# First mixer of a two-block transformer: each gate product in three parts between the steps of a dilated-attention unit, the branch sums alone in three weight chunks

**Trace summary.** The page is one execution under the profiler, slowest core; times in us unless marked ns, Lnnn a source line. Parts: engine busy times, 40 slices in busy tenths (PEclk is TensorE's granted clock), DMA queues, the critical chain, the costliest instruction groups (busy, mean ns, idle before and its releaser), DMA issues.

```text
span 3231.4 us, 32832 instructions
## 1 busy us (share of the span) xinstructions
PE 3050.5 (94%) x13526; PEld 2451.0 (76%) x13526; DVE 1122.9 (35%) x1951; ACT 1047.2 (32%) x1358; POOL 1275.3 (39%) x956
## 2 busy tenths in 40 slices
PE   7999988988899999998999988999999999989998
PEld 5888856765688778886788867787877867768886
DVE  6354035734322221103322036666661141142201
ACT  3222133214323332223322134454442243332322
POOL 2454423322007534454444433344325434444443
PEclk9999998889789999999999989999999999999999
DMA  6554211111004322221222221121212222212222
GB/s 250 196 189 187 93 62 61 66 40 39 21 14 143 104 78 92 99 97 65 99 98 92 104 73 68 66 79 66 79 53 92 92 91 92 92 66 97 99 92 91
DMA packets 42566, 296.75 MB, mean 92 GB/s; under 512 B 4657, under 2 KB 6961, under 8 KB 9522
## 3 DMA queue, kind: packets, MB, share of 16 engines
q1 hardware_dynamic: 37184, 263.47, 22.9%
q10 hardware_dynamic: 5234, 31.20, 2.5%
HBM read 292.55 MB, written 2.10 MB: 91 GB/s over the span
## 4 chain that ended last, share of the span: by engine, by line
PE 86%; DVE 7%; ACT 3%; issue 2%; DMA 1%; POOL 1%; ACTq 0%; SPq 0%; DVEq 0%
PE PS L208 23%; PE PS L210 23%; PE PS L209 23%; PE PS L1495 2%; PE PS L1349 1%; DVE TR L355 1%; PE PS L1320 1%; ACT WHI L181 1%; PE PS L1184 1%; PE PS L452 1%; PE PS L1512 1%; POOL WLO L194 1%; PE PS L2079 1%; DVE X L360 1%; PE PS L854 1%
## 5 line engine op out<-in xcount | busy, mean ns | idle before, releaser
L194 POOL TENSOR_TENSOR WLO<-RAW,WHI 128x512 fp32r<-128x512 f32 x952 | 1275.1, 1371 | 1929.3 <-ACT WHI L181 1929.2
L208 PE MATMUL PS<-AHI,WHI 128*128 128x512 f32 x2328 | 934.4, 401 | 47.2 <-DVE ALO L364 18.5
L209 PE MATMUL PS<-ALO,WHI 128*128 128x512 f32 x2328 | 914.9, 393 | 0.0
L210 PE MATMUL PS<-AHI,WLO 128*128 128x512 f32 x2328 | 914.8, 393 | 0.0
L181 ACT ACTIVATE WHI<-RAW 128x2048 fp32r<-128x2048 f32 x238 | 454.9, 1912 | 533.0 <-DMA RAW<-in_weights 509.4
L208 PEld LDWEIGHTS PS<-AHI,WHI 128*128 128x128 f32 x2328 | 442.9, 190 | 151.4 <-issue 42.2
L209 PEld LDWEIGHTS PS<-ALO,WHI 128*128 128x128 f32 x2328 | 443.3, 190 | 95.4 <-issue 5.8
L210 PEld LDWEIGHTS PS<-AHI,WLO 128*128 128x128 f32 x2328 | 442.2, 190 | 94.9
L208 PE MATMUL PS<-HHI,WHI 128*128 128x512 f32 x704 | 274.0, 389 | 0.3 <-DVE MOD L460 0.3
L210 PE MATMUL PS<-HHI,WLO 128*128 128x512 f32 x704 | 273.9, 389 | 0.0
L209 PE MATMUL PS<-HLO,WHI 128*128 128x512 f32 x704 | 273.9, 389 | 0.0
(11 more groups left out here) (376 smaller groups left out, 3707.1 us busy)
## 6 DMA issues: line engine op xcount, KB each, us to landing
RAW<-in_weights SPq DMA_DIRECT2D x238, 1024.0 KB, 4.8
MW<-in_w_mod ACTq DMA_DIRECT2D x10, 2560.0 KB, 9.9
MWF<-in_w_mod SPq DMA_DIRECT2D x8, 1024.0 KB, 15.3
MW<-in_w_mod SPq DMA_DIRECT2D x1, 2560.0 KB, 29.1
X<-in_xT SPq DMA_DIRECT2D x1, 2048.0 KB, 14.3
out_xT<-X ACTq DMA_DIRECT2D x8, 256.0 KB, 2.0
MEMT<-in_memT ACTq DMA_DIRECT2D x1, 1024.0 KB, 5.2
MASKB<-in_consts ACTq DMA_DIRECT2D x1, 576.0 KB, 3.8
```

The lines of the kernel that those rows point to most:

```text
L194: m = pool.tensor_tensor(WLO[:, n % SLOTS, cols], RAW[:, n % SLOTS, cols], WHI[:, n % SLOTS, cols].bitcast(F32), ALU.subtract)
L208: pe.matmul(out, WHI[:, slot, cols], hi, start=first, stop=False)
L209: pe.matmul(out, WHI[:, slot, cols], lo, start=False, stop=False)
L210: return pe.matmul(out, WLO[:, slot, cols], hi, start=False, stop=last)
```

**Timings so far.**

- time, median of 3 runs: 3232.71 us (3229.76 to 3235.28)
- time of the profiled execution: 3233.09 us
- span of the profiled execution: 3231.4 us
- TensorE (PE) busy: 3050.5 us, 94%
- chain that ended last, share of PE: 86%
- VectorE, ScalarE, GpSimd busy: 35%, 32%, 39%
- mean granted TensorE clock: 0.957 of full speed
- VectorE product of a branch sum and its gate (line 739), mean of one: 686 ns
- weight chunks made into high parts (line 181): 238

**Computes.**

```python
def hybrid_mixer(u, pos, w_in, g_cq, g_ckv, w_uq, w_uk, w_uv, w_iq, w_up_a, w_up_b, w_o):
    proj = u @ w_in
    ...
    c_q, c_kv, k_rope, k_idx, w_idx, qkv_b, gates = jnp.split(proj, splits, axis=-1)
    ...
    o_a = dsa_branch(c_q, c_kv, k_rope, k_idx, w_idx, pos, w_uq, w_uk, w_uv, w_iq)
    o_b = dilated_branch(qkv_b.reshape(B, S, 3, N_GROUPS_B, H_B, D_HEAD_B), pos)
    g_a, g_b = jnp.split(gates, 2, axis=-1)
    z = jax.nn.sigmoid(g_a) * (o_a @ w_up_a) + jax.nn.sigmoid(g_b) * (o_b @ w_up_b)
    return z @ w_o
```

**Change tried.** The 16 gate products of the first mixer move out of the gated sum and in among the 16 dilated units. Each is cut in three parts (9, 9 and 6 matmuls), which stand before the scores, between scores and transposes, and between transposes and values; the last four steps of the loop have 2, 2, 1 and 1 parts. The raw gate is copied to SBUF by ScalarE. To make room in PSUM the dilated units give up their second buffer of scores and of transposes. The masks are loaded earlier, in the heads stage. The branch sums follow by themselves, with weights packed in three chunks; the sigmoids are then taken in SBUF. The gates and branch weights of the first mixer take 11 chunks in place of 16.

```diff
+        MASKB = sb("MASKB", [P, 9, P], F32, R + 15.5)
...
+                if p == NP - 2:
+                    c = CONST_AT["near0"]
+                    act.dma_start(MASKB[:, :, :], io["consts"][:, c:c + 9 * P].rearrange("p (m k) -> p m k", k=P)) \
+                        .then_inc(*in_maskb.up(by=16))
...
-        MASKB = sb("MASKB", [P, 9, P], F32, R + 67)
-        SMB = sb("SMB", [P, 2, 6 * P], F32, R + 77)
-        PTB = sb("PTB", [P, 2, 6 * P], F32, R + 87)
+        SMB = sb("SMB", [P, 2, 6 * P], F32, R + 8)
+        PTB = sb("PTB", [P, 2, 6 * P], F32, R + 67)
         OBH, OBL = sb("OBH", [P, 2, S], F32R, R + 0), sb("OBL", [P, 2, S], F32R, R + 4)
-        in_maskb = signal("in_maskb")
+        GA, GB, GC = (sb(n, [P, k, S], F32, R + at) for n, k, at in (("GA", 4, 95), ("GB", 4, 56), ("GC", 8, 73)))
         b_mm, b_low, b_exp, b_inv, b_p, bt_mm, ptb_copy, ob_mm, ob_hi, ob_lo = (x.of("dilated") for x in (
             at_mm, at_low, at_exp, at_inv, at_p, turn_mm, pt_copy, out_mm, out_hi, out_lo))
+        g_copy = signal("g_copy")
         UNITS = [(hp, r, f) for hp in range(2) for r in range(4) for f in range(2)]
         NU = len(UNITS)
 
+
+        PARTS = [3] * 14 + [2, 2, 1, 1]
+
+        def gates_of(i):
+
+            buf, k = ((GA, i), (GB, i - 2), (GC, i - 4), (GC, i - 4))[i // 2]
+            return buf[:, 2 * k:2 * k + 2]
+
         def units_on_pe():
+            state = {"part": 0}
+
+            def gate_part():
+                g, part = divmod(state["part"], 3)
+                state["part"] += 1
+                if g % 2 == 0 and part == 0:
+                    state["n"], state["slot"] = take()
+                n, slot = state["n"], state["slot"]
+                if g >= 2 and part == 0:
+                    pe.wait_ge(*g_copy(g - 2))
+                elif part == 0:
+                    pe.wait_ge(*vb_copy(2, 3))
+                for q in range(*((0, 3), (3, 6), (6, 8))[part]):
+                    at = q * 2 * P + g % 2 * P
+                    m = three(PS[:, 5 + g % 2], slot, slice(at, at + P), A[q], q == 0, q == DB - 1)
+                if part == 2:
+                    m.then_inc(*g_mm.up(0, g // 2, g % 2))
+                    if g % 2:
+                        freed[n] = g_mm(0, g // 2, 1)
+
             def scores(n):
                 (hp, r, f), u = UNITS[n], n % 2
                 rows = slice(f * 64, f * 64 + 64)
-                if n >= 2:
-                    pe.wait_ge(*b_low(n - 2, 1))
-                elif n == 0:
+                if n:
+                    pe.wait_ge(*b_low(n - 1, 1))
+                else:
                     pe.wait_ge(*oa_lo(NP - 1))
                 for j in range(4):
-                    m = pe.matmul(PS[:, 2 * u, j * P:(j + 1) * P], QKB[rows, hp, r::4], QKB[rows, 6 + hp, j::4],
+                    m = pe.matmul(PS[:, 0, j * P:(j + 1) * P], QKB[rows, hp, r::4], QKB[rows, 6 + hp, j::4],
...
             def turned(n):
                 u = n % 2
                 pe.wait_ge(*b_p(n))
-                if n >= 2:
-                    pe.wait_ge(*ptb_copy(n - 2, 0))
+                if n:
+                    pe.wait_ge(*ptb_copy(n - 1, 1))
                 for j in range(4):
-                    m = pe.transpose(PS[:, 4 + u, j * P:(j + 1) * P], SMB[:, u, j * P:(j + 1) * P], IDENT[:, :])
+                    m = pe.transpose(PS[:, 2, j * P:(j + 1) * P], SMB[:, u, j * P:(j + 1) * P], IDENT[:, :])
                 m.then_inc(*bt_mm.up(n, 0))
-                if n >= 1:
-                    pe.wait_ge(*ptb_copy(n - 1, 1))
                 for j in range(2):
-                    m = pe.transpose(PS[:, 6, j * P:(j + 1) * P], SMB[:, u, S + j * P:S + (j + 1) * P], IDENT[:, :])
+                    m = pe.transpose(PS[:, 3, j * P:(j + 1) * P], SMB[:, u, S + j * P:S + (j + 1) * P], IDENT[:, :])
                 m.then_inc(*bt_mm.up(n, 1))
 
             def values(n):
...
             for n in range(NU + 2):
+                gate_part()
                 if n < NU:
                     scores(n)
+                if PARTS[n] > 1:
+                    gate_part()
                 if 0 < n <= NU:
                     turned(n - 1)
+                if PARTS[n] > 2:
+                    gate_part()
                 if n > 1:
                     values(n - 2)
 
         def units_on_act():
-            act.wait_ge(*oa_lo(NP - 1))
-            c = CONST_AT["near0"]
-            act.dma_start(MASKB[:, :, :], io["consts"][:, c:c + 9 * P].rearrange("p (m k) -> p m k", k=P)) \
-                .then_inc(*in_maskb.up(by=16))
+            def keep_gate(g):
+                act.wait_ge(*g_mm(0, g // 2, g % 2))
+                act.activation(gates_of(g // 2)[:, g % 2], PS[:, 5 + g % 2], ACT.Copy).then_inc(*g_copy.up(g))
+
+            done = 0
             for n in range(NU + 2):
                 if n < NU:
...
+                if sum(PARTS[:n + 1]) >= 3 * (done + 1):
+                    keep_gate(done)
+                    done += 1
...
+                if n % 2 and n < NU:
+                    feed()
...
-        SG, TZ = sb("SG", [P, 2, S], F32, R + 77), sb("TZ", [P, 2, S], F32, R + 81)
+        TZ = sb("TZ", [P, 2, S], F32, R + 52)
         SQ = sb("SQ_mix1", [P, 2, S], F32, R + 88)
-        pe.wait_ge(*ob_lo(1))
-        gated_sum(0, [(OAH[:, k], OAL[:, k]) for k in range(4)], [(OBH[:, k], OBL[:, k]) for k in range(2)],
-                  SG, TZ, ZH, ZL, lambda f, i: 0.0)
+        BRANCHES = ([(OAH[:, k], OAL[:, k]) for k in range(4)], [(OBH[:, k], OBL[:, k]) for k in range(2)])
+
+        def sum_on_pe():
+
+            at = 0
+            for i in range(DB):
+                if i >= 2:
+                    pe.wait_ge(*tz(0, i - 2, 1))
+                for f, rhs in enumerate(BRANCHES):
+                    if i == 0 and f:
+                        pe.wait_ge(*ob_lo(1))
+                    for q, x in enumerate(rhs):
+                        if at % 16 == 0:
+                            n, slot = take()
+                        m = three(PS[:, 2 * (i % 2) + f], slot, slice(at % 16 * P, (at % 16 + 1) * P), x,
+                                  q == 0, q == len(rhs) - 1)
+                        at += 1
+                        if at % 16 == 0:
+                            freed[n] = u_mm(0, i, f)
+                    m.then_inc(*u_mm.up(0, i, f))
+
+        def sum_on_act():
+            act.preload_act_table_set("sigmoid_and_others")
+
+            def open_gates(i):
+                g = gates_of(i)
+                act.activation(g, g, ACT.Sigmoid).then_inc(*sg.up(0, i))
+
+            act.wait_ge(*g_copy(2 * DB - 1))
+            open_gates(0)
+            for i in range(DB):
+                if i + 1 < DB:
+                    open_gates(i + 1)
+                act.wait_ge(*z_sum(0, i))
+                act.activation(ZH[:, i], TZ[:, 0], ACT.Copy).then_inc(*z_hi.up(0, i))
+                if i in (1, 3, 6):
+                    feed()
+
+        def sum_on_dve():
+            for i in range(DB):
+                dve.wait_ge(*sg(0, i))
+                for f in range(2):
+                    dve.wait_ge(*u_mm(0, i, f))
+                    if i and f == 0:
+                        dve.wait_ge(*z_lo(0, i - 1))
+                    dve.tensor_tensor(TZ[:, f], PS[:, 2 * (i % 2) + f], gates_of(i)[:, f], ALU.mult) \
+                        .then_inc(*tz.up(0, i, f))
+                dve.wait_ge(*tz(0, i, 1))
+                dve.tensor_tensor(TZ[:, 0], TZ[:, 0], TZ[:, 1], ALU.add).then_inc(*z_sum.up(0, i))
+                dve.wait_ge(*z_hi(0, i))
+                dve.tensor_tensor(ZL[:, i], TZ[:, 0], ZH[:, i].bitcast(F32), ALU.subtract).then_inc(*z_lo.up(0, i))
+
+        sum_on_pe()
+        sum_on_act()
+        sum_on_dve()
         act.wait_ge(*z_lo(0, DB - 1))
         act.preload_act_table_set("natural_log_exp_and_others")
-        square_linear(1, [(ZH[:, k], ZL[:, k]) for k in range(DB)], lambda q: z_lo(0, q), m=0)
+        pe.wait_ge(*tz(0, DB - 2, 1))
+        square_linear(1, [(ZH[:, k], ZL[:, k]) for k in range(DB)], lambda q: z_lo(0, q))
...
-        chunk(blocks(w1["w_in"][:, 3016:4040][:, c]), blocks(w1["w_up_b"][:, c]))
-        chunk(blocks(w1["w_in"][:, 4040:5064][:, c]), blocks(w1["w_up_a"][:, c]))
+        chunk(blocks(np.concatenate([w1["w_in"][:, 3016:4040][:, c], w1["w_in"][:, 4040:5064][:, c]], 1)))
+    ups = [blocks(w1[n][:, d * P:(d + 1) * P]) for d in range(DB) for n in ("w_up_a", "w_up_b")]
+    ups = np.concatenate(ups, 1)
+    for c in range(0, ups.shape[1], CH):
+        chunk(ups[:, c:c + CH])
```

More of the change, by code:

```diff
@@ L1114, in mixer1 @@
         NP = H_A // 2
-        kr_set = signal("kr_set")
+        MASKB = sb("MASKB", [P, 9, P], F32, R + 15.5)
+        kr_set, in_maskb = signal("kr_set"), signal("in_maskb")
         oa_mm, oa_hi, oa_lo = out_mm, out_hi, out_lo
@@ L1314, in scores @@
                 rows = slice(f * 64, f * 64 + 64)
-                if n >= 2:
-                    pe.wait_ge(*b_low(n - 2, 1))
-                elif n == 0:
+                if n:
```

(25 more changed lines are left out.)

**After the run.** Run time stayed within half a per cent, down by 0.19%.

| | before | after |
|---|---|---|
| median of 20 runs | 3234.39 us | 3228.11 us (3223.98 to 3231.84) |
| ratio to before, 95% interval | | 0.9981 (0.9974 to 0.9988) |
| span of the profiled execution | 3231.4 us | 3226.5 us |
| mean granted TensorE clock | 0.957 | 0.962 |

The kernel became faster by 6 us, a third of the 18 us that the forecast time implies against this median. Of the 20 runs of before one was disturbed (7616 us) and is left out of the ratio.

A forecast was written before the change was run, and what follows sets the result against it. The prediction took TensorE to bound the stretch, with its clock as the larger term. Waits 4.5 plus clock 18 minus costs 6 made 16 us less, 3216 us, range 3204 to 3232.

The forecast's parts named there:

- the clock term: In the dilated units: low clock costs 27 us in 16 units; dense gate matmuls between thin steps win back 18 us.
- the 1.7 that half speed implies: In each dilated unit: about half of its 6.9 us runs at the low level and could lose 1.7 us.
- the waits of 4.5 us: TensorE waits to be filled: 1.4 us first scores, 1.7 us first transposes (masks), 1.4 us before the gated sum.
- gate matmuls between thin steps give clock back: In the dilated units: dense gate matmuls between all thin steps return about two thirds of 27 us, 18 us.
- the branch sums alone would cost 3 to 4 us: In the sums: VectorE needs about 4.9 us a tile against TensorE's 4.1, costing TensorE some 3 to 4 us.
- late chunks, single buffers and the table load: A late weight chunk, single buffers of scores and transposes, and the table load may cost 2 us more.
- The rival: Units and sum: 27 us stay, VectorE and chunks cost 12 us against 4.5 won, 3240 us; slower by over 0.2%: 0.07.
- its 6 for costs: Subtracted in the forecast: 3 to 4 us for the sum, 2 for late chunk, single buffers and table load.

**Why the prediction was right on the direction and wrong on the size.**

Call the stretch the time from the last matmul of the first branch's heads to the first of the product with `w_o`. It can be added up from parts that were measured alone. (Gates and sums are products of 128x512 fp32r matmuls; a dilated unit is scores, transposes and values in f32.) 528 matmuls of gates and sums at 0.2275 us are 120.1 us; 16 dilated units with full clock, as seen when all gates were put ahead of them, are 16 x 5.37 = 85.9 us; together 206.0 us.

| kernel | what is added to 206.0 us | sum | measured |
|---|---|---|---|
| before | waits 4.5; the rest, 20.5, is the low clock (58 us low, 14 x 1.47) | 231.0 | 231.0 |
| after | 16 x 0.31 for switching; 8 low stretches x 1.6 | 223.8 | 223.8 |
| all gates ahead of all units | wait 1.4; the rest, 12.4, is the low clock (38 us low, 9 low stretches) | 219.8 | 219.8 |
| gates whole, ahead of each unit | 16 x 0.21; 7 x 1.6 | 220.6 | 220.8 |
| scores in two halves | 16 x 0.81; none | 219.0 | 219.1 |
| stationary operand of the scores adjacent | 16 x (0.31 - 0.22); 5 x 1.6 | 215.4 | 215.8 |
| moving operand adjacent | 16 x (0.31 - 0.12); 7 x 1.6 | 220.2 | 220.3 |
| both operands adjacent | 16 x (0.31 - 1.57); none | 185.8 | 186.0 |

(The price of switching is the step at full clock less its 24 gate matmuls and 5.37: 11.14 - 5.46 - 5.37 = 0.31 us after; 11.04 gives 0.21 with whole products, 11.64 gives 0.81 with halved scores. In the rows of before and of all gates ahead the cost of the low clock is what is left over, so their sums fit by construction; the others test the prices. Before had 14 low stretches, the first one longer; 1.47 us is the price of one in a unit of 6.84 us against 5.37.)

What a switch consists of can be read from the starts of the matmuls. At full clock the gate matmuls of a step take 0.5 us more than their bare 5.46 us when cut in three groups and 0.2 us more as one group, so about 0.2 us for each change to them and back. With the gates in three parts the transposes give back 0.23 us (0.57 us when a gate part follows, 0.80 when the values do). Scores in two halves take 2 x 1.70 us in place of 3.11, which is why that kernel pays 0.81 us for as many changes. Whether it is the type, f32 or fp32r, or the shape of the matmuls that costs at a change was not separated.

**The main cause of the outcome: the clock term, forecast at 18 us back, was worth 8 us, and switching between the units' work and the gate matmuls, which the forecast had at nothing, took 5 of these.** Time at the low level fell, from 58 to 27 us, but two things made this cheap. First, a low stretch in the kernel before cost 1.5 us and not the 1.7 that half speed implies, and there were 14 and not 16, so at most 20.5 us were to be had and not 27. Second, eight low stretches stayed, one in about every two units, and each now falls on gate matmuls right behind the scores, which follow the clock fully: a step with one takes 12.73 us, one without 11.14 us. So 12.8 us were still paid. That the scores standing alone for 3.1 us set these off is shown by cutting them in two: the clock was then 1.00 throughout and the stretch fell to 219.1 us. It is shown again by reading both of their operands from adjacent columns, which cut them to 1.54 us: no low stretch among the units, and 3192.35 us. Leaving the transposes and values right behind the scores, 5.4 us together, drew no more low stretches: seven.

**Nor did the mixing itself earn these 8 us.** With all gates ahead of the units, none among them and the rest of the change kept, the low clock cost 12.4 us, as little as the 12.8 with the mixing. Against that kernel mixing lowered the low time from 38 to 27 us, but what was left fell on work that follows the clock, so nothing was gained: 0.4 us more for the clock, 5.0 for switching, 1.4 less waiting, 4.0 us more in the stretch (223.8 against 219.8). In the medians the kernel with the gates kept apart took 3225.47 us, ratio 0.9966 (0.9954 to 0.9978) against 0.9981 (0.9974 to 0.9988) for the change, which is no slower. Why the units were at the low level for 38 us there and for 58 in the kernel before, though TensorE's work in them is the same, is open: the early masks, the missing waits and the single buffers were not undone one by one.

Point by point:

- That the waits of 4.5 us (first scores, masks, the last low part of branch b) would fill: right; TensorE is busy 191.00 of 191 us.
- That gate matmuls between thin steps give clock back, about two thirds of 27 us: this is the step that failed. The low time did fall with the mixing, but the term came to 20.5 - 12.8 = 7.7 us, and the kernel without any mixing had as much of it (20.5 - 12.4 = 8.1).
- That the branch sums alone would cost 3 to 4 us, since VectorE needs 4.9 us a tile: this was wrong, the cost was nothing. From their first matmul (1035.10) to the first of the product with `w_o` (1067.87) it is 32.77 us for 144 matmuls, their bare pace. Lines of VectorE in the sums (1513 adds the two products, 1515 makes the low part):

```profile
L1513 DVE TENSOR_TENSOR TZ<-TZ 128x512 f32<-128x512 f32 x8 | 9.2, 1149 | 0.3
L1515 DVE TENSOR_TENSOR ZL<-TZ,ZH 128x512 fp32r<-128x512 f32 x7 | 5.5, 781 | 4.9 <-ACT ZH L1499 4.9
```

  The addition took 1.15 us on average, not the 1.4 us that it took in the gated sum of the kernel before, where GpSimd was busy 81.77 of 119 us; here GpSimd was busy 11.92 of 33. Single additions took 0.69 us at 1040.24 and 1044.32, while GpSimd was idle, and 1.55 us at 1056.93, while it was busy. A tile so took VectorE 4.08 us (1042.46 to 1046.54) to 4.72 us (1055.60 to 1060.32), close to TensorE's 4.1. The lag that was left cost nothing: VectorE began the products of the last tile at 1068.21, when TensorE was already in the product with `w_o`.
- That late chunks, single buffers and the table load might cost 2 us: they cost nothing that shows, but what was left out, the switches between the units' f32 matmuls and gate matmuls, cost 5.
- The rival, that the scores pull the clock down and the low stretches fall on gate matmuls: right in kind, as each of the eight that stayed falls there, but they were eight and not as many as before; the sum paced by VectorE and the waits for chunks that it added did not come.

Put together: 4.5 + 7.7 - 5.0 = 7.2 us, the 7.2 us of the stretch; the medians show 6.3 us. The forecast had 4.5 + 18 - 6. That its 6 for costs is near the 5.0 measured is luck: the sum, the late chunks, the buffers and the table load, for which it stood, cost nothing. And that the direction was right rests on the filled waits and on a fall of the low clock that also came without the mixing.

The Trainium skill, "TensorE: Matmul & The Clock Gate", section "Why this matters for your kernels", advises against idle gaps between bursts of matmuls to avoid drops of the clock. In the trace of the changed kernel the clock fell eight times without such a gap: TensorE was busy for all 191.00 us, the scores before each fall included.

**What to carry to other kernels.**

Before pricing a low clock by its mean, look which instructions stand in the low stretches and whether their pace changes between the levels: here the strided scores lost nothing there (3.12 us at either level), while dense matmuls started every 0.43 us and not every 0.23. Interleaving dense work lowered the low time but moved the rest of it onto the dense work and paid at each switch, so look first at the thin work itself (here its strided operands: reading them from adjacent columns took 37.8 us off the stretch, while mixing made it 4 us longer than with the gates kept apart). To judge a change that mixes two kinds of work, run one kernel in which they stand one after the other and all else is kept.

**What the runs showed of the hardware that was not expected.**

- Scores on 64 rows with operands of every fourth f32 column took 3.12 us a unit at the clock of 0.50 and at 1.00; with both operands adjacent 1.54 us; with one of them adjacent still 2.89 and 3.0 us. The weight load is listed with 328 ns when strided, with 204 ns when it alone is adjacent and with 188 ns when both are.

```profile
L1353 PEld LDWEIGHTS PS<-QKB x128: 304/328/329, 846.6 to 1020.3; 64*128 64x128 f32 x128
L1353 PE MATMUL PS<-QKB x128: 412/412/596, 846.6 to 1020.5; 64*128 64x128 f32 x128
```

```profile
L1353 PEld LDWEIGHTS PS<-QKB x128: 182/188/188, 851.1 to 989.3; 64*128 64x128 f32 x128
L1353 PE MATMUL PS<-QKB x128: 272/272/373, 851.1 to 989.4; 64*128 64x128 f32 x128
```

  The first two lines are of the changed kernel, the others with both operands adjacent. The Trainium skill, "SBUF — State Buffer", section "Specifications (TRN2)", gives cachelines of 16 bytes and says that at least two hits a line are needed for full bandwidth; a step of four f32 is 16 bytes, one hit a line. The runs agree with it; that one strided operand alone keeps nearly the whole loss is measured here.
- TensorE's clock went to the low level while it was busy all the time, right behind 3.1 us of such scores, and did not do so behind 1.7 us of them (scores in two halves: 1.00 over 186 us). It did not do so behind each 3.1 us either: eight times in 16 units.
- Between the units' f32 matmuls and fp32r gate matmuls a step lost 0.21 us with one change to and fro, 0.31 us with three where scores, transposes and values stand apart, and 0.81 us with three where the scores are cut in two.
- An addition of two 128x512 f32 tiles in SBUF took VectorE 0.69 us while GpSimd was idle and 1.55 us while GpSimd made low parts.
